# A two-layer encoder trunk on eight cores: inputs and outputs laid out by the host, features first, and no transposes on the chip

### What does this kernel compute?

```python
D_MODEL = 1024; SEQ = 4096; DEC_SEQ = 64; PAST_LEN = 1024; FOX_HEADS = 8; FOX_HEAD_DIM = 64
CONV_DIM = 512; MEM_LEN = 256; MEM_HEADS = 4; MEM_HEAD_DIM = 128; D_FF = 2816
def post_norm(x, y, g, b):
    return layer_norm(DEEPNORM_ALPHA * x.astype(jnp.float32) + y.astype(jnp.float32), g, b, x.dtype)
def even_projections(x, w_in, b_f):
    z = x @ w_in
    q, k, v, f, h, bg, cg = jnp.split(z, EVEN_SPLITS, axis=-1)
...
    logf = jax.nn.log_sigmoid(f.astype(jnp.float32) + b_f.astype(jnp.float32))
    return q.reshape(hs), k.reshape(hs), v.reshape(hs), logf, cg * h, bg
...
            q, k, v, logf, pre, bg = even_projections(yp, w_in_even[e], b_forget[e])
            att = fox_attention_prompt(q, k, v, logf)
            hist = jnp.pad(pre, ((0, 0), (CONV_WIDTH - 1, 0), (0, 0)))
            conv = bg * causal_short_conv(hist, conv_w[e])
            mix_p = jnp.concatenate([att, conv], axis=-1) @ w_out_even[e]
...
            u, vn = gmlp_gate_inputs(yp, w_in_odd[o], b_in_odd[o], gmlp_norm_g[o], gmlp_norm_b[o])
            mix_p = (u * gmlp_spatial_prompt(vn, gmlp_w_s[o], gmlp_b_s[o])) @ w_out_odd[o]
...
        yp = post_norm(yp, mix_p, ln_g[layer, 0], ln_b[layer, 0])
        mk, mv = memory_kv(mem_prompt, mem_w_k[layer], mem_w_v[layer])
        yp = post_norm(yp, memory_attention(yp, mk, mv, mem_w_q[layer], mem_w_o[layer]), ln_g[layer, 1], ln_b[layer, 1])
        yp = post_norm(yp, swiglu(yp, ffn_w_gate[layer], ffn_w_up[layer], ffn_w_down[layer]), ln_g[layer, 2], ln_b[layer, 2])
```

### Which lines change?

The host now passes every input in the order in which the chip keeps it: x, the K cache, the memory, the gMLP mixing weights with features (or positions) first, the weights in blocks that are one contiguous row for each partition. y, K and the memory K leave the chip features first, and the host turns them. All transposes are gone, and so are their copies out of PSUM. K is computed features first (weights stationary, 512 tokens moving) and is stored, and cast into its place by GpSimd. The projection's x has two buffers of a whole tile, loaded in two halves. The memory keys are computed once (before, once in each layout). The sample's cache K and V have two buffers. The hidden x between stages 2 and 3 is stored tile by tile.

```diff
-    for s in blocks_of(t):
-        a = at + 0.4 * s
-        old = x_before(t, s)
-        o.add('POOL', ('xl', t, s), 1.0, a - 12 if t != 0 else -80 + s, [('xT',) + old] if old else [], mb=0.5)
-        o.add('PE', ('xT', t, s), 0.46, a, [('xl', t, s)] + (last_uses if not z else []), banks=[('xT', t, s)])
-        o.add('DVE', ('xe', t, s), 1.1, a, [('xT', t, s)] + (last_uses if not z else []), frees=[('xT', t, s)])
+    halves = [0] if z else [0, 1]
+    for s in halves:
+        o.add('POOL', ('xl', t, s), 1.0, at - 14 + s if t != 0 else -80 + s, last_uses, mb=0.1 if z else 1.05)
+    whole = [('xl', t, s) for s in halves]
...
-    for s in range(1 if z else 2):
-        old = before_in(XP_BLOCKS, XP_AT, (p, s), 2)
-        a = at - 14 * u + 2 * s
-        o.add('SP', ('px', p, s), 0.3, a - 6, [('pT',) + old + (1,)] if old else [('mE',)], mb=0.5)
-        for h in range(2):
-            o.add('PE', ('pT', p, s, h), 0.45, a + h, [('px', p, s)] + ([('psp', prev2)] if i > 1 else [('mE',)]), banks=[('pT', p, s, h)])
-            o.add('DVE', ('pe', p, s, h), DVE_US(512), a + h, [('pT', p, s, h)] + ([('psp', prev2)] if i > 1 else [('mE',)]), frees=[('pT', p, s, h)])
+    o.add('SP', ('px', p), 0.3, at - 14 * u - 6, [('psp', prev2)] if i > 1 else [('mE',), ('w0E',)], mb=1.05)
...
-            for s in range(3):
-                for half in range(2):
-                    o.add('PE', ('y', i, s, half), 0.5, at + 115 + 3 * s + half, [('aff', ln, 4 * half + 3)], banks=[('y', i, s, half)])
-                    j = (i * 3 + s) * 2 + half
-                    o.add('ACT', ('yo', i, s, half), ACT_US(512), at + 116 + 3 * s + half, [('y', i, s, half)] + ([('ys', j - 3)] if j >= 3 else []),
-                          frees=[('y', i, s, half)])
-                    o.add('SP', ('ys', j), 0.3, at + 117 + 3 * s + half, [('yo', i, s, half)], mb=0.26)
+            for h in range(2):
+                o.add('SP', ('ys', i, h), 0.3, at + 100 + h, [('aff', ln, c) for c in range(4 * h, 4 * h + 4)], mb=n * 2048 / 1e6)
...
-                elif kind in ('Ak', 'Av'):
+                elif kind == 'Ak':
+                    _, t, c = it
+                    x_here(t)
+                    ps = take(it, ('dve', ('Aks', t, c)))
...
+                        w = block_here(t, f'K{c // 2}')
+                        last = chain(two(ps), range(8), lambda kc: w[:, kc, (c % 2) * 128:(c % 2 + 1) * 128], over_x(t), 0, 7)
...
-                    for half in range(2):
-                        w = block_here(t, kind[1].upper() + str(half))
-                        last = chain(ps[0:sw, half * 256:(half + 1) * 256], range(8), lambda kc: over_x(t)(kc)[:, s * 128:s * 128 + sw], lambda kc: w[:, kc, :], 0, 7)
-                    last.then_inc(*pe.done(it))
-                elif kind == 'AkT':
...
-                            for c in range(4):
-                                last = tr(out=asb(ps[:, :])[:, (s * 4 + c) * 128:(s * 4 + c + 1) * 128], in_=kbf[s][:, c * 128:(c + 1) * 128], identity=ident_b[:])
...
+                        for blk in BLOCKS if t > 1 else []:
+                            for key in uses_of(t - 2, blk):
+                                pool.wait_ge('pe', key)
...
+                        e.dma_start(out=xb[t % 2][:, h, :, :].rearrange("p c x -> p (c x)"), in_=xp[2 * t + h]).then_inc(*pool.landed(f'xl{2 * (t % 2) + h}', it))
...
-                    e.dma_start(out=W0[i], in_=W['win0'][:, :, BLOCK_COL[blk]:BLOCK_COL[blk] + 256]).then_inc(*pool.landed(f'ws{i}', it))
+                    e.dma_start(out=W0[i].rearrange("p a b -> p (a b)"), in_=win0[i]).then_inc(*pool.landed(f'ws{i}', it))
...
+                            e.tensor_copy(out=KT[t][:, s, :], in_=stg[i][:, :]).then_inc(*pool.done(it))
...
+                    elif p == 'k':
+                        dma(out=fkp[s, :, t * 512:(t + 1) * 512], in_=stg[i][:, :]).then_inc(*sp.landed(f'so{i}', it))
...
+                        dma(out=XP[i % 2].rearrange("p c x -> p (c x)"), in_=xp[p]).then_inc(*sp.landed(f'px{i % 2}', it))
...
+                    dma(out=yp[i, :, 4 * h * n:(4 * h + 4) * n].rearrange("p (c x) -> p c x", c=4), in_=XT[r % 2][:, 4 * h:4 * h + 4, 0:n]).then_inc(*sp.landed(f'ys{r % 2}{h}', it))
```

More of the change, by code:

```diff
@@ L201 @@
 PIECE_AT = {p: i for i, p in enumerate(PIECES)}
[L202 to L206, removed]
+BLOCKS = [(p, s) for p in PIECES for s in range(1 if p == 'S' else 2)]
 BLOCKS = ['K0', 'K1', 'V0', 'V1', 'Q0', 'Q1', 'H0', 'G0', 'B0', 'H1', 'G1', 'B1']
@@ L241, in uses_of @@
     for tt in [t] + (['S'] if t == 2 else []):
-        if w in 'KV':
-            out += [('A' + w.lower(), tt, s) for s in blocks_of(tt)]
+        if w == 'V':
+            out += [('Av', tt, s) for s in blocks_of(tt)]
+        elif w == 'K':
+            out += [('Ak', tt, c) for c in (2 * j, 2 * j + 1)] if tt != 'S' else [('Ak', 'S', 0)]
         elif w == 'Q':
@@ L309, in pre_jobs @@
             a = at + step * (0.3 + 2 * i + 0.5 * s)
-            o.add('PE', ('A' + p, t, s), PE_US(16, 256), a, [('xe', t, s), ('wl', wt, p.upper() + '0'), ('wl', wt, p.upper() + '1')], banks=[('A' + p, t, s)])
+            if p == 'k':
+                o.add('PE', ('Ak', t, s), 1.0 if z else PE_US(8, 512), a, whole + [('wl', wt, f'K{j}') for j in ((0, 1) if z else (s // 2,))], banks=[('Ak', t, s)])
+            else:
+                o.add('PE', ('Av', t, s), PE_US(16, 256), a, [('xl', t, s // 2), ('wl', wt, 'V0'), ('wl', wt, 'V1')], banks=[('Av', t, s)])
             old = before_in(STAGED, STAGED_AT, (p, t, s), NSTG)
@@ L315, in pre_jobs @@
             if p == 'k':
-                kold = [('AkT', t, s // 2 - 1)] if s >= 2 else [('AkT', t - 1, 1)] if not z and t > 0 else []
-                o.add('POOL', ('sck', t, s), 0.7, a, [('Aks', t, s)] + kold)
+                free = [('scat', h) for h in range(8)] + [('mE',)] if not z and t >= 4 else [('mE',)] if z else []
+                o.add('POOL', ('sck', t, s), 0.7, a, [('Aks', t, s)] + free)
             elif z:
@@ L324, in pre_jobs @@
     if z:
[L325 to L332, removed]
         for j in range(2):
             a = at + step * (4.2 + j)
-            o.add('PE', ('Aq', t, j), 0.5, a, [('xe', t, 0), ('wl', wt, f'Q{j}')], banks=[('Aq', t, j)])
+            o.add('PE', ('Aq', t, j), 0.5, a, whole + [('wl', wt, f'Q{j}')], banks=[('Aq', t, j)])
             o.add('DVE', ('Aqe', t, j), 0.3, a, [('Aq', t, j)], frees=[('Aq', t, j)])
@@ L360, in pre_jobs @@
         for w, d in (('H', 0), ('G', 0.4), ('B', 0.8)):
-            o.add('PE', ('A' + w.lower(), t, cc), mm, a + d * step, [('xe', t, blocks_of(t)[-1]), ('wl', wt, f'{w}{j}')], banks=[('A' + w.lower(), t, cc)])
+            o.add('PE', ('A' + w.lower(), t, cc), mm, a + d * step, whole + [('wl', wt, f'{w}{j}')], banks=[('A' + w.lower(), t, cc)])
         o.add('ACT', ('Ahs', t, cc), ACT_US(nn), a, [('Ah', t, cc)] + ([('Ap1',) + old] if old else []), frees=[('Ah', t, cc)])
@@ L495, in post_residual @@
 def post_residual(o, p, k, m, a, w2, i):
-    first = [('pe', p, s, h) for s in range(1 if p == 'S' else 2) for h in range(2)] if k == 0 else [('paf', p, 0, c) for c in (2 * m, 2 * m + 1)]
+    first = [('px', p)] if k == 0 else [('paf', p, 0, c) for c in (2 * m, 2 * m + 1)]
     o.add('DVE', ('pre', p, k, m), DVE_US(w2), a, [('pwo' if k == 0 else 'pmo', p, m)] + first, frees=[('pr', p, k, m)])
@@ L539, in memory_jobs @@
         a = at + 8 + 26 * l
-        for j in range(2):
-            o.add('PE', ('mkT', l, j), PE_US(16, 256), a + 2 * j, [('mTe', 0), ('mTe', 1), ('mw', 'k', l)], banks=[('mkT', l, j)])
-            o.add('ACT', ('mke', l, j), ACT_US(512), a + 2 * j, [('mkT', l, j)], frees=[('mkT', l, j)])
         for part in ('k', 'v'):
[L544 to L551, removed]
+            for j in range(2):
+                a2 = a + 2 * j + (8 if part == 'v' else 0)
+                pe_key = ('mkT', l, j) if part == 'k' else ('mo', 'v', l, j)
+                own = ('mke' if part == 'k' else 'mvc', l, j)
+                o.add('PE', pe_key, PE_US(16, 256) if part == 'k' else PE_US(8, 512), a2, [('mTl',), ('mw', part, l)], banks=[pe_key])
+                o.add('DVE', own, DVE_US(512), a2, [pe_key], frees=[pe_key])
+                o.add('ACT', ('mso', part, l, j), ACT_US(512), a2, [pe_key] + ([('mout',) + M_OUT[n - 2]] if n >= 2 else []), frees=[pe_key])
+                o.add('SP', ('mout', part, l, j), 0.3, a2, [('mso', part, l, j)], mb=0.26)
                 n += 1
@@ L568, in sample_jobs @@
         a = at + u * 2 * c
[L569 to L572, removed]
+        o.add('POOL', ('skl', c), 1.0, a - 14, done + ([('ss', 2 * c - 3), ('ss', 2 * c - 4)] if c >= 2 else []), mb=0.5)
+        o.add('POOL', ('svl', c), 1.0, a - 13, done + ([('so_', 2 * c - 3), ('so_', 2 * c - 4)] if c >= 2 else []), mb=0.5)
         for e in range(2):
@@ L758, in gmlp_jobs @@
     o.add('SP', ('mo1',), 0.5, base + 12, [('dn', last, 5)] + gst, mb=0.84)
-    o.add('POOL', ('kms1',), 0.9, base - 35, fin(21), mb=0.5)
```

(83 more changed lines are left out.)

534 lines of the change are left out of this document (168 added, 366 removed).

### Where does the old version spend its time?

The page is one execution under the profiler, slowest core; times in us unless marked ns, Lnnn a source line. Parts: engine busy times, 40 slices in busy tenths (PEclk is TensorE's granted clock), DMA queues, the critical chain, the costliest instruction groups (busy, mean ns, idle before and its releaser), DMA issues.

```text
span 4166.3 us, 72067 instructions; the slowest of 8 cores (4133.4 to 4166.3 us)
## 1 busy us (share of the span) xinstructions
PE 3794.8 (91%) x24366; PEld 2227.6 (53%) x24366; DVE 1792.9 (43%) x2798; ACT 2019.3 (48%) x3647; POOL 1224.5 (29%) x1444
## 2 busy tenths in 40 slices
PE   7777889888888889999999998878888999999998
PEld 4444545444444366666666664444445666666666
DVE  2344655644445553223222237686775222322222
ACT  1344656767777763223222246767776223332223
POOL 2113365433345542112111114455464111000011
PEclk9888999999999999999999999999989999999999
DMA  9888879878564338445542152221234311112100
GB/s 176 189 174 169 194 185 235 179 195 193 155 183 143 123 121 186 96 69 81 99 88 59 36 155 42 69 72 44 75 109 151 94 39 39 39 46 62 44 30 29
DMA packets 362553, 464.75 MB, mean 112 GB/s; under 512 B 50700, under 2 KB 298648, under 8 KB 360152
## 3 DMA queue, kind: packets, MB, share of 16 engines
q1 hardware_dynamic: 213336, 364.69, 28.2%
q0 software_dynamic: 148864, 95.45, 18.6%
HBM read 446.31 MB, written 156.38 MB: 145 GB/s over the span
## 4 chain that ended last, share of the span: by engine, by line
PE 77%; DMA 7%; ACT 6%; DVE 4%; issue 4%; POOL 1%; SPq 1%; another core or an unknown queue 0%; DVEq 0%; ACTq 0%; POOLq 0%
PE ps L1051 45%; PE ps L1359 15%; PE ps L1112 4%; ACT big L1505 3%; PE ps L1436 3%; PE ps L1089 2%; PE ps L1445 2%; DMA fkp<-big 2%; DMA big<-pw_d 1%; DVE big L2096 1%; PE ps L1483 1%; DMA big<-win 1%; DMA big<-cfv 1%; PE ps L1381 1%; PE ps L1196 1%
## 5 line engine op out<-in xcount | busy, mean ns | idle before, releaser
L1051 PE MATMUL ps<-big 128*128 128x384 bf16 (+5 forms) x13752 | 2189.1, 318 | 114.4 <-DVE big L2177 29.4
L1051 PEld LDWEIGHTS ps<-big 128*128 128x128 bf16 x13752 | 1308.7, 99 | 935.0 <-issue 218.6
L1505 ACT ACTIVATE big<-ps,big 128x512 bf16<-128x512 f32 (+3 forms) x1152 | 672.3, 652 | 276.5 <-PE ps L1089 228.5
L1359 PE MATMUL ps<-big 128*128 128x384 bf16 (+1 forms) x3872 | 623.7, 324 | 0.0
L2111 DVE TENSOR_TENSOR big<-ps,big 128x384 bf16<-128x384 f32 (+1 forms) x484 | 263.8, 550 | 789.0 <-PE ps L1051 709.4
L1658 ACT ACTIVATE big<-ps 128x384 f32<-128x384 f32 (+1 forms) x484 | 232.6, 482 | 654.5 <-PE ps L1051 634.0
L1359 PEld LDWEIGHTS ps<-big 128*128 128x128 bf16 x3872 | 378.8, 98 | 240.8
L1669 ACT ACTIVATE big<-big 128x384 f32<-128x384 f32 (+1 forms) x352 | 173.1, 514 | 628.1 <-DVE big L2076 580.5
L2076 DVE SCALAR_TENSOR_TENSOR big<-big,ps 128x384 f32<-128x384 f32 (+1 forms) x352 | 188.5, 546 | 559.2 <-PE ps L1359 505.1
L2441 POOL TENSOR_TENSOR big<-big 128x384 bf16<-128x384 f32 (+1 forms) x176 | 177.2, 1011 | 818.9 <-DVE big L2076 816.8
L1112 PE MATMUL ps<-big 128*128 128x512 bf16 (+3 forms) x1152 | 323.2, 375 | 69.3 <-ACT big L1505 48.4
(11 more groups left out here) (241 smaller groups left out, 3482.8 us busy)
## 6 DMA issues: line engine op xcount, KB each, us to landing
big<-pw_d SPq DMA_DIRECT2D x128, 512.0 KB, 5.6
big<-x SPq DMA_DIRECT2D x30, 1536.0 KB, 7.7
big<-w_d SPq DMA_DIRECT2D x72, 512.0 KB, 6.7
x<-big SPq DMA_DIRECT2D x20, 1536.0 KB, 6.7
big<-v_d SPq DMA_DIRECT2D x144, 192.0 KB, 5.8
big<-x POOLq DMA_DIRECT2D x30, 768.0 KB, 7.3
big<-fw_d SPq DMA_DIRECT2D x44, 512.0 KB, 8.2
big<-xp SPq DMA_DIRECT2D x32, 512.0 KB, 6.7
```

What stands on the lines that cost most here:

```text
L1051: i = mm(out, lhsT=lhs(kc), rhs=rhs(kc), start=(kc == first), stop=(kc == last))
L1359: last = mm(ps[:, 0:n], lhsT=dw(m // 2)[:, kc, (m % 2) * 128:(m % 2) * 128 + 128], rhs=HT[:, kc, 0:n], start=(kc == 0), stop=(kc == 21))
L1505: run(out=Pb[g % 4][:, e, qlo:512], in_=bank(('s', g, e))[:, qlo:512], func=AF.Exp, bias=biasb[t % 2][:, b, h:h + 1], scale=0.125).then_in ...
```

### What were the times without the change?

| | us |
|---|---|
| time, median of 3 runs | 4158.87 (4158.1 to 4160.57) |
| profiled execution, span of its slowest core (core 6) | 4166.3 |
| spans of the eight cores in it | 4133.4 to 4166.3 |
| busy TensorE (PE) | 3794.8 (91%) |
| busy ScalarE (ACT) | 2019.3 (48%) |
| busy VectorE (DVE) | 1792.9 (43%) |
| busy GpSimd (POOL) | 1224.5 (29%) |
| mean granted clock of TensorE, core 6 | 0.963 of full speed |

### What did the forecast say?

The prediction took TensorE as the limit over most of the span, less full in the mixer. It summed 40 + 60 + 25 = 125 us, from 4158.9 to 4034 us, range 3985 to 4080 us.

### What happened to the run time?

Run time went down by 1.6%.

The changed kernel takes 4093.6 us, the median of three runs (4090.7, 4093.6 and 4095.7), against 4159.62 us before, the median of four: a ratio of 0.984 (95% interval 0.9823 to 0.9858), 66 us less. The prediction was 125 us less, 4034 us, and its range ended at 4080 us. In some runs the four cores of one half of the chip (a die) are granted a lower clock and take longer, and the numbers here leave such a die out.

A forecast was written before the change was run, and what follows sets the result against it.

The forecast's parts named there:

- y's transposes: Last stage, where TensorE works 652.55 of 666.00 us: 39.9 us of busy time removed, about 40 us to come off whole.
- the rest in the mixer: Mixer: of the other 85 us of removed TensorE time about 60 us count, the rest turns into longer waits.
- loads in long contiguous rows: First 300 us: long contiguous rows instead of 1 KB pieces ease the loads, where TensorE idles 54 us; 25 us gained.
- The strongest way to the other side: K's products and queries wait for whole 512-token tiles; late loads cost 20 us in each of eight, about 4180 us.

### Why was the prediction wrong: a part of the gain was counted in busy time, and the layout of the weights cost time?

The direction and the reason for it were right. The kernel became faster because TensorE paces most of it and the change takes the transposes from TensorE, whose busy time fell from 3794.8 to 3683.1 us, by 112 us where 125 were counted on. Taking y's transposes alone from the kernel before brought it to 4126 to 4145 us, and putting some 60 us of idle products into the mixer of the changed kernel made it 39 us slower by the ratios to before. The size was wrong: 66 us were measured (4159.6 to 4093.6 us, ratio 0.984, interval 0.9823 to 0.9858) where 125 were forecast, as 40 for y's transposes in the last stage, 60 for the rest in the mixer, and 25 from loads in long contiguous rows in the first 300 us.

**The step that failed most: contiguous loads were to ease the first 300 us by 25 us.** The weights, which were the loads in 1 KB pieces, gave the opposite. TensorE idled 84 us from 60 to 300 us after the change and 54 us before. With nothing but the weight matrices put back in row-major order, in pieces of 1 to 4 KB, the changed kernel fell to 4069 to 4081 us in four runs (ratio to before 0.9791, interval 0.9765 to 0.9816). The mean of its eight cores was 4056.6 us at the median of all such runs, against 4074.8 us with contiguous weights, with no overlap between seven runs and nine; in the rounds that both kernels shared, the means of the cores of a die are 18 us apart too, again without overlap. So the weights' layout costs this kernel about 18 us: a term of +25 was really -18, which is 43 of the missing 59 us. What the new layout of x and of the caches is worth by itself was not tried.

How it costs is seen in the traces. The casting loads go through a software queue and the stores and reloads through a hardware queue, on the same 16 DMA engines. From 20 to 100 us a packet of the software queue grew from 634 bytes in 80 ns to 3823 bytes in 394 ns, and the hardware queue moved 3.7 MB a core where it had moved 6.3. The stores of V's working copy took 24.3 us to land instead of 9.8. From 180 to 300 us the stores of K took 30.9 us with contiguous weights and 12.7 us row-major, while those of V took 11.4 and 25.8 us. Just behind, TensorE waits for the reload of an input weight: 8 us at the median core in the changed kernel that ran beside the row-major one, and not at all in the row-major one. The eight casts of the output projection's weights bring this wait: with them in large pieces it stood in 39 of 40 cores, with them row-major in none of 24, also where they alone were put back. It makes about 8 of the 14 us by which the row-major kernel was ahead at the 2000th matmul of TensorE. The Trainium skill, in DMA: Bandwidth & Descriptors, section Queues, rings and completion order, says that each DMA engine "round-robins between the queue rows it has work for, at *packet* granularity". The traces agree with it from 20 to 100 us, where one queue's packets took five times as long, and the other's stores of V's copy two and a half times; from 180 to 300 us the stores of K fit it and those of V go the other way. The projections wait for the staging buffers that such stores free.

That the layout costs 18 us is measured, and where more than half of it arises; that the packets' size is the cause of the late reload, and what makes the rest, is argued or open. Two more things limit the reading. The same contiguous weights, given alone to the kernel before, changed nothing (ratio 1.0002, interval 0.9986 to 1.0019), although the K stores there were delayed too, from 7.5 to 19.8 us, and the wait for the reload of an input weight grew from at most 4.3 us to 6.1 to 8.6 us in a core. It lost 9 us by the 2000th matmul and had them back by a fifth of the attention. Why the changed kernel does not win them back is not settled. And the most striking wait is not the cost: the 39.3 us in which TensorE stood from 65 to 104 us vanished when the input and memory weights alone were put back, yet 5% of the attention was done at 245 us instead of 246. The lead of 22 us at the 350th matmul had shrunk to 2 us at the 600th.

**y's transposes: 40 us forecast, 29 measured.** The term was the sum of busy time of 256 transposes, taken to come off whole. In the chain of waits four of them cost 0.44 us, which makes 29 us for 66 groups. The last stage took 899 us before and 873 after, and 873 us in a kernel where y alone was changed; the tail behind the last gate or up product took another 20 us before and 17 in both others. The Trainium skill, in Perfetto Trace Analysis, section Identifying the Most-Contended Engine, says that the busy share of matmuls is not a good measure of how close a kernel is to the engine's limit, because pipelined instructions look smaller in the trace. Here busy time misled too, but by being too large: 39.9 us of it were worth 29.

**The mixer: 60 us forecast, 30 to 48 measured, 50 to 65 once the layout of the weights is set apart.** The first product of the feed-forward came at 1560 to 1571 us in three kernels with the mixer of the kernel before, at 1523 to 1530 in three executions of the changed kernel, and at 1507 and 1510 in two with row-major weights. So the term was about right only apart from the layout, and partly by luck. The forecast of 60 was reached from 85 us of busy time less a guess for waits; by the time between starts only about 59 us of TensorE time leave the mixer. Putting about as much in idle products back there lengthened it by 37 to 43 us, about two thirds. The rest is lost to waits, those for the exponentials among them, which grew from 48.4 to 61.5 us at the value products and from 17.0 to 32.0 us at the scores. If the gain is more than two thirds of 59 us, it must come in part from waits that stood ahead of the removed transposes (17.5 us at those of x and one of 10.6 us at those of the sample's K in the kernel before). This last step is argued from the trace and was not isolated.

Together, in the median core: 29 from y, 61 from the mixer, 3 in the middle, less 20 for the layout, is 73 us (the median core's span fell from 4150.6 to 4076.8 us). The 61 and the 20 share the scatter of the one row-major execution: set against the changed kernel that ran beside it, they are 61 and 14. The measured time is that of the slowest core over several runs, and gives 66.

**The strongest way to the other side did not happen.** It was that K and the queries would wait for whole tiles of x in every one of eight tiles. After the change no wait of TensorE for x is among its waits up to 1850 us; before, its transposes waited 9.7 us for it.

### What carries over to other kernels?

Take the worth of a removed TensorE instruction from the step between its neighbours in the chain of waits, not from the busy column: for short fp32 transposes busy time overstated it by more than a third (39.9 us against 29). Longer contiguous loads were not free here, where stores and reloads share the DMA engines: look at who waits for whom. In this kernel the bulk casts that are not urgent were better left in small pieces (4069 to 4081 us against 4087 in the same rounds); in the kernel before it made no difference, so the layout of inputs should be tried in each kernel, and apart from the removal of transposes. When a long wait is removed, compare the progress some hundred instructions later before counting it as gained.

### What did the runs show of the hardware that was not expected?

- Fewer DMA packets for the same 464 MB did not shorten the kernel: with contiguous weights it moved them in 189234 packets and took 4087 us, with row-major weights in 283378 packets and took 4069 to 4081 us in the same rounds. With packets of 3823 bytes instead of 634 the software queue used 394 ns for each instead of 80, 9.7 bytes a nanosecond instead of 7.9, only a fifth better.
- Four fp32 transposes of 128 columns held the next product up by 0.44 us, 0.11 us each, while the busy column gave 0.16 us each and the mean duration is 0.28 us.
- TensorE's granted clock was 0.66 of full from 60 to 120 us with the 39.3 us wait in it, and 0.91 in the kernel without that wait. Most of that fell into the wait itself: the clock was granted at 0.50, the lower of its two levels, from 70 to 111 us, and TensorE worked again from 105 us. Sixteen products of 256 columns took 3.57 us then and 1.92 us at 118 us, at full clock, so the lower clock cost 2 to 3 us beyond the wait.
